# A fifth pair of gate tiles moved into the seven-product projection stage of a hybrid attention layer, fp32 on one core

### Which function is being tuned?

```python
h = rms_norm(x, g_mix)
proj = h @ w_in                       # 1024 -> 3*512 + 512 + 2*128 + 2*1024
qa, ka, va, qb, kb, vb, gate_logits = split(proj)
y_a = chunk_band_relbias_attention(qa, ka, va, rel_table) @ w_branch_a   # 8 heads, band of 9 chunks of 64
y_b = sliding_window_sink_gqa(rope(qb), rope(kb), vb, sinks) @ w_branch_b  # window of 2 chunks
g_a, g_b = split(sigmoid(gate_logits + b_gate))
x = x + (g_a * y_a + g_b * y_b) @ w_out
h2 = rms_norm(x, g_ffn)
gate, up = split(h2 @ w_gate_up)
x = x + (silu(gate) * up) @ w_down
```

### What was edited?

IN_GATES goes from 4 to 5. The fifth pair of gate tiles becomes one more pair of the projection stage (seven products, four inner steps each, for each layer), with its loads, splits, sums and stores; two tiles of the plain kind are gone, which are 32 gate steps per layer. All 32 are taken from those among the attention runs, 104 before and 72 after, by new entries of the two lists. The eight steps ahead of the attention and the last tile behind it stay. Per phase this makes: first A phase from 24 to 16, the other A phases from 10 to 6; the first three B phases from 14 to 10; the last B phase stays at 8.

```diff
-IN_GATES = 4
+IN_GATES = 5
 GATE_TILES = 2 * (KT - IN_GATES)
@@
-FILL_A = ((8, 4, 4, 2, 2, 2, 2, 0),) + ((2, 2, 2, 1, 1, 1, 1, 0),) * (GROUPS - 1)
-FILL_B = ((4, 4, 3, 3),) * (GROUPS - 1) + ((2, 2, 2, 2),)
+FILL_A = ((8, 3, 3, 2, 0, 0, 0, 0),) + ((2, 2, 2, 0, 0, 0, 0, 0),) * (GROUPS - 1)
+FILL_B = ((3, 3, 2, 2),) * (GROUPS - 1) + ((2, 2, 2, 2),)
```

### What did one profiled run look like?

The page is one execution under the profiler, slowest core; times in us unless marked ns, Lnnn a source line. Parts: engine busy times, 40 slices in busy tenths (PEclk is TensorE's granted clock), DMA queues, the critical chain, the costliest instruction groups (busy, mean ns, idle before and its releaser), DMA issues. The chain is left out here.

```text
span 2610.0 us, 35611 instructions
## 1 busy us (share of the span) xinstructions
PE 2574.6 (99%) x12824; PEld 2096.9 (80%) x12824; DVE 1824.1 (70%) x3319; ACT 1045.2 (40%) x2071; POOL 285.3 (11%) x442
## 2 busy tenths in 40 slices
PE   8999999999999999999999999999999999999998
PEld 6888777788888888888788887777888888888886
DVE  8766555554888778768996665555458778776687
ACT  6222456532533333344542225664235333333444
POOL 0000322344000000000000012224430000000000
PEclk9999999999999999999999999999999999999999
DMA  4323543353132233395423244424422233235843
GB/s 153 123 105 125 164 136 114 123 178 128 57 117 101 89 113 122 97 279 161 150 105 121 101 147 148 141 83 162 161 105 85 90 113 121 81 105 162 261 117 125
DMA packets 201518, 337.47 MB, mean 129 GB/s; under 512 B 18817, under 2 KB 81153, under 8 KB 201345
## 3 DMA queue, kind: packets, MB, share of 16 engines
q1 hardware_dynamic: 193120, 312.00, 36.4%
q10 hardware_dynamic: 8224, 23.20, 2.6%
HBM read 241.28 MB, written 92.93 MB: 128 GB/s over the span
## 5 line engine op out<-in xcount | busy, mean ns | idle before, releaser
L1386 PE MATMUL ps<-op_hi,up_hi 128*128 128x512 f32 x1232 | 479.9, 389 | 2.5 <-DVE third_sum L2944 2.5
L1388 PE MATMUL ps<-op_hi,up_lo 128*128 128x512 f32 x1232 | 479.3, 389 | 0.0
L1387 PE MATMUL ps<-op_lo,up_hi 128*128 128x512 f32 x1232 | 479.3, 389 | 0.0
L1386 PE MATMUL ps<-in_hi,up_hi 128*128 128x512 f32 x728 | 285.9, 393 | 2.1 <-DVE up_lo L2450 2.1
L1387 PE MATMUL ps<-in_lo,up_hi 128*128 128x512 f32 x728 | 284.5, 391 | 0.0
L1388 PE MATMUL ps<-in_hi,up_lo 128*128 128x512 f32 x728 | 284.4, 391 | 0.0
L1386 PEld LDWEIGHTS ps<-op_hi,up_hi 128*128 128x128 f32 x1232 | 231.3, 188 | 50.8 <-issue 3.3
L1387 PEld LDWEIGHTS ps<-op_lo,up_hi 128*128 128x128 f32 x1232 | 231.3, 188 | 48.2
L1388 PEld LDWEIGHTS ps<-op_hi,up_lo 128*128 128x128 f32 x1232 | 231.3, 188 | 47.9
L2050 ACT ACTIVATE up_hi<-up_raw 128x512 fp32r<-128x512 f32 x252 | 158.0, 630 | 278.5 <-PE ps L1388 271.6
L1386 PE MATMUL ps<-act_hi,dn_hi 128*128 128x512 f32 x616 | 240.2, 390 | 1.2 <-DVE dn_lo L3119 1.2
(11 more groups left out here) (253 smaller groups left out, 4820.1 us busy)
## 6 DMA issues: line engine op xcount, KB each, us to landing
up_raw<-w_gu SPq DMA_DIRECT2D x42, 1024.0 KB, 5.2
act_raw<-ff_saved SPq DMA_DIRECT2D x154, 256.0 KB, 2.8
w_quarter<-w_lin SPq DMA_DIRECT2D x52, 512.0 KB, 4.5
w_raw<-w_lin SPq DMA_DIRECT2D x48, 512.0 KB, 4.2
ff_saved<-ff_block SPq DMA_DIRECT2D x88, 256.0 KB, 2.0
ff_saved<-ff_mix SPq DMA_DIRECT2D x66, 256.0 KB, 2.0
gated<-gates_saved SPq DMA_DIRECT2D x32, 512.0 KB, 4.2
dn<-w_dn_a SPq DMA_DIRECT2D x48, 256.0 KB, 4.0
```

The costliest lines, as they stand in the source:

```text
L1386: pe.matmul(out, w1, x1, start=first, stop=False, skip_group_check=True)
L1387: pe.matmul(out, w1, x0, start=False, stop=False, skip_group_check=True)
L1388: return pe.matmul(out, w0, x1, start=False, stop=last, skip_group_check=True)
```

### How fast was the old version?

| | before |
|---|---|
| median of 3 runs | 2611.38 us (2609.62 to 2613.55) |
| the profiled execution | 2611.81 us, span 2610.0 us |
| TensorE matmuls, busy | 2574.6 us (99%) |
| weight loads, busy | 2096.9 us (80%) |
| VectorE busy | 1824.1 us (70%) |
| ScalarE busy | 1045.2 us (40%) |
| GpSimd busy | 285.3 us (11%) |
| granted TensorE clock, mean | 0.997 |

### What did the forecast say?

TensorE, busy 99% of the span, was taken as the bound: +38.0 us in projection, -43.4 us from 64 removed gate steps, +4.1 us kept as waiting, net -1.3 us; 2610 us predicted, range 2602 to 2620 us.

### What happened to the run time?

The edit hardly moved the run time (+0.2%).

The changed kernel takes 2617.26 us (median of 10 runs, 2614.38 to 2619.13) against 2611.29 us (10 runs) before: 6.0 us slower, ratio 1.002 with a 95% interval of 1.0012 to 1.0029. The profiled execution took 2617.06 us, with a span of 2615.3 us.

The account below looks back on a forecast made before the run.

Parts of the forecast that it names:

- the fifth pair adds 56 inner steps at the full rate: Projection stage: 28 more inner steps per layer, 0.68 us each, following one another without a gap, add 38.0 us.
- the fourth A runs of groups two to four give nothing back: Attention: VectorE is held by rotary sums and scores already wait 0.32 us, so 4.1 us stay as waiting.
- the late A runs (fifth to seventh) would give back all of their steps: Attention: without its only step a run would be about 3.8 us against 3.0 us of ScalarE work, saving the step's time.
- B runs lose one of three or four steps and have room: Attention, B runs: each removed step of 0.68 us was taken as returned, with no waiting added to the sum.
- The prediction's way to the other side: Fourth and later A runs: two thirds of 36 steps' time become waits, 16 us instead of 4, 2622 us; slower: 0.23.

### Why the prediction of no change was wrong

The prediction said 2610 us, 1.3 us less than before; the change made the kernel 6.0 us slower. The time lay within its range of 2602 to 2620 us, but the change moved it the other way, and clear of noise (ratio 1.0012 to 1.0029); slower by over 0.2% had been given a chance of 0.23.

The main cause: TensorE waits for VectorE's row maxima at two places of most groups, at the end of the third of the four B runs and of the fourth of the eight A runs, and the change takes 12 of its 64 gate steps from there, six from each. Together these twelve returned 0.6 us of their 8.2 us. Of the 43.5 us that 64 steps are worth at 0.68 us each, 34.0 us came back, while the fifth pair cost 38.1 us in the projection stage; 7.5 of the missing 9.5 us lie at these two places. When six of the changed kernel's steps were moved from the first to the third B runs and six from the second to the fourth A runs, and nothing else was changed, the kernel took 2609.2 us instead of 2617.3 us. When instead the VectorE operations that stand there ahead of the maxima (the sum of the sinks with its reciprocal, and the rotary sum) were put behind them, with the steps as the change gives them, it took 2607.9 us beside 2612.7 us for the kernel before on the same chip.

Step by step:

- That the fifth pair adds 56 inner steps at the full rate, 38.0 us, was right: a pair takes 19.04 us before and after, 38.1 us for two layers.
- That the fourth A runs of groups two to four give nothing back, because VectorE's rotary sum stands ahead of the second maximum, was right in mechanism and near in size: 4.1 us were forecast as kept, and 3.2 us were. With the sum put behind that maximum these runs fell from 3.31 to 2.71 us.
- That the late A runs (fifth to seventh) would give back all of their steps was nearly right: in groups two to four 11.0 of 12.2 us came back. In the first group, where three runs lost two steps each, 7.1 of 8.2 us did. The missing 2.4 us were not in the sum; 0.8 us of them are a new wait for a row maximum at the end of the first group's fifth run (0.40 us in each layer), the rest is not traced to a cause.
- "B runs lose one of three or four steps and have room" is the step that failed. The first B run indeed had room (5.91 us became 5.23 us), and so had the second and the fourth. In the third B run the last maximum had been read out 0.13 us before the next scores began, in the kernel before, and their weight loads had already waited 0.17 us for it. The six third B runs took 26.04 us with three steps and 26.35 us with two, so six steps worth 4.1 us returned nothing and the runs grew by 0.3 us, a loss of 4.4 us that the sum had at nothing. With VectorE's inverse (the sum of the sinks and its reciprocal) put behind the maxima they took 3.64 or 3.65 us each, 21.9 us in all. That shows that these two operations, ahead of the maxima in VectorE's order, held the next scores, and no shortage of time on either engine; VectorE had waited 0.97 us before them for ScalarE's exponential of the sinks.
- The third B runs even became longer, which no counting of steps would give. In three of the six a VectorE sum of eight columns took 0.69 to 0.74 us instead of 0.17 us, with GpSimd's 0.73 us scaling beside it. With that scaling cut to a few columns, the same three sums took 0.17 us and their runs, over 4.6 us before, came to 4.1 us.
- The prediction's way to the other side, a chain of maximum, exponential and copies in the fourth and later A runs that shorter runs no longer cover (2622 us), had the right sign and a like cause but the wrong place: it had 16 us turn into waits in those runs, where 5.6 us did not come back, and the largest single part, 4.4 us, was in the B runs.

The account is 38.1 us added less 34.0 us returned, or 4.1 us. The profiled execution shows 5.3 us. The other 1.1 us lie in the first pairs of both layers' projections, whose code is untouched there: they took 2.6 us more in the first layer and 1.5 us less in the second. A fall of the granted clock, in the first layer after the change and in the second before it, stands in both: it makes 1.5 of the 2.6 us and more than all of the 1.5 us. The other 1.0 us of the first layer are in its third pair (20.07 us, with a 0.5 us wait for ScalarE), which took from 19.04 to 20.43 us in the kernels run, all with the same code there. The medians differ by 6.0 us; what the last 0.7 us are stays open. So of the 7.3 us between forecast and result, the third B runs make 4.4 us and the late A runs 2.4 us, the fourth A runs take off 0.9 us, and the rest is the first pairs and what is open.

### What carries over to other kernels?

Filler work that is given out among the steps of a dependent chain is worth its time only where its absence shortens that step, so before some of it is taken away, read each kind of step: how long before the filled engine's next instruction did the thing that it waits for land? Where that is a tenth of a microsecond, take nothing, and take more from a neighbour with 1 us of room. One instance of a kind with a different neighbour in program order, such as the third of four like runs, can be the one that binds. And look at what stands on an in-order engine ahead of the operation that frees a buffer: here moving one sum with its reciprocal and one rotary sum behind it took off 9.4 us, where the arithmetic saved is worth 5.4 us.

### What did the runs show of the hardware?

- A VectorE operation of 8 columns, with two inputs in SBUF, took 0.17 us alone and up to 0.74 us when a GpSimd operation had just started: one began at 391.68 us, 0.07 us behind a GpSimd scaling of 256 columns that took 0.73 us, and ended within 0.03 us of it. With the GpSimd operation made small, all sixteen took 0.17 us. The Trainium skill, page "SBUF — State Buffer", section "Who interferes with whom", says that a VectorE instruction with two SBUF inputs contends with a GpSimd instruction that reads SBUF, and that the order of issue decides which of the two blocks; these runs agree. How small the operation is does not protect it, and here the changed schedule brought both together more often: the sums that were slowed by more than 0.1 us numbered none before and nine after.
- TensorE's matmul busy share in the attention stretches was 99% before and 97% after, its weight-load share 75% and 73%. Its idle time there grew from 2.6 to 11.5 us, which is 8.9 of the 9.5 us that did not come back. The Trainium skill, page "Perfetto Trace Analysis", section "Identifying the Most-Contended Engine", advises to judge TensorE's headroom by arithmetic use and weight-load share instead of matmul busy time. No run here tests that for the headroom; for the time lost by this change, the matmul gaps and what ended them told nearly all, and the 9.0 us that moving VectorE's operations took out of the attention came out of those gaps (11.5 us before the moves, 2.7 us after them).
- The granted clock fell for a short stretch from 2.4 GHz to 1.2 GHz, at differing places in different executions: its mean was 0.88 from 35 to 45 us and 0.97 from 45 to 60 us in the changed kernel, 0.89 from 1315 to 1330 us in the kernel before and in the one with VectorE's inverse put behind the maxima, and full in all of these stretches in the one whose steps were moved to the third B and fourth A runs. TensorE had gaps in these stretches (7.5 of 10 us busy, 12.9 of 15 us busy) in the executions with the fall and without it. The pair of tiles with a fall took 1.5 to 1.7 us longer (23.02 us after the change and 21.47 us before it in the first layer, 21.42 and 23.07 us in the second); the ten executions of the kernel after differ by up to 4.8 us.
